# Half sums of weight blocks on VectorE alone, and separate releases of the high and low parts, in an encoder trunk of Strassen-like products

## The chip, the cores and the metric

One core of a Trainium2 chip runs the whole program in one launch. The metric is the device time of one execution in microseconds (us), median of several runs; lower is better.

## The reference

A trunk of two layers over x of shape (1, 256, 2048) in float32. Each layer is a mixer and an MLP, each behind an RMSNorm and with a residual; a last RMSNorm ends it. What bears on this case are the products with the weights:

```python
def sq_relu_mlp(xn, w_up, w_down):            # w_up 2048 x 8192, w_down 8192 x 2048
    return jnp.square(jax.nn.relu(xn @ w_up)) @ w_down

def short_conv_mixer(xn, w_in, conv_w, w_out):    # w_in 2048 x 6144, w_out 2048 x 2048
    b_gate, c_gate, h = jnp.split(xn @ w_in, 3, axis=-1)
    u = c_gate * h
    conv = lax.conv_general_dilated(u, conv_w[:, None, :], ...)   # depthwise, width 3
    return (b_gate * conv) @ w_out

for l in range(2):
    h = h + (diff_hgrn_mixer(...) if l == 0 else short_conv_mixer(...))
    h = h + sq_relu_mlp(rms_norm(h, mlp_norm_g[l]), mlp_w_up[l], mlp_w_down[l])
return rms_norm(h, final_norm_g)
```

Layer 0's mixer is differential attention beside a gated recurrence, with projections of 2048 x 8192 in and 2048 x 2048 out.

## The kernel before, in words

**Number format.** Each float32 operand of a weight product is split in two: a high part in the rounded format that TensorE reads (fp32r), and a low part, the rest. A product is three matmuls: high by high, low by high, high by low. ScalarE makes the high part of the weights, `w_hi` (an ACTIVATE with Copy, L441 and L568), and VectorE the low part, `w_lo` (raw weights minus high part, L452 and L572). One such piece, an *entry*, is two rows of 128 x 512 weights; both `w_hi` and `w_lo` are rings of HALVES = 4 entries, and 1004 entries pass through them.

**The ring's semaphores.** `hi_ready` counts high parts made, `lo_ready` low parts made, `w_used` entries that TensorE is through with: the last matmul of an entry, on its low part, increments it. ScalarE makes entry e when `w_used` says that e - 4 is done (L440, L567), VectorE makes its low part when `hi_ready` says that the high part is there (L451, L571), and TensorE waits for `hi_ready` ahead of an entry's high-part matmuls and for `lo_ready` ahead of its low-part ones.

**Slots and stages.** The work is a row of slots of two entries. The first 80 slots are layer 0's mixer. Then come three stages, MLP 0, the convolution mixer and MLP 1, each with 8 plain slots, rounds of 22 slots (7, 3 and 7 rounds), and 8 slots at its end.

**A round** makes a product of a 2 x 2 block matrix in seven products instead of eight (Strassen's scheme in Winograd's form), P1 to P7, for the next 1024 columns of the up projection; between them stand the eight pieces D0 to D7 of the down projection of what the round before has made. The order is written out: `ROUND = ["P1", "D0", "P5", "D1", "P7", "D2", "P6", "D3", "P3", "D4", "P4", "D5", "P2", "D6", "D7"]`. A P is two slots, four entries of six matmuls each (L1157, L1160 on the high part, L1165 on the low part). A D is one slot, two entries of twelve matmuls each (L471, L473, L480). So each takes 24 matmuls of 512 columns, but a P needs twice as many entries split in that time.

**Weight blocks and half sums.** P1, P3 and P2 take the weight blocks B11, B22 and B21 as they are. P5, P7, P6 and P4 take sums, built up in place: B11 += B12 (P5), B12 += B22 (P7), B11 += B22 (P6), B11 += B21 (P4). A block is 1024 rows by 512 columns and lies in one of three buffers; its two halves (4 x 512 for each partition, 1 MB) are summed apart. `SUMS_DVE` (L82) lists the halves that VectorE sums (L1946, in `block_sum`): both of P5, the first of P7, P6 and P4. The second halves of these three are made by a DMA from SBUF to SBUF that adds to its destination, issued by GpSimd (L893), once the other block has landed and the last reader of the block's old value has its low part. `added` counts its landing, `sums` the halves made by VectorE; ScalarE waits for the one or the other ahead of the high part (L1479 to L1482).

**Order on the engines.** While TensorE is at slot s, ScalarE and VectorE split slot s + 2, after a P also s + 3. In VectorE's loop over `ROUND` (the rounds of `stage`, at the end of the vector block) the order for a P is: split(slot + 2), which is the D behind it; `block_sum` of the next P; split(slot + 3), the first slot of that P; then `hidden_lo` (low part of the hidden activations, L2021) and `combine` (sums of products, L1968), where the round has one. For D1, D3, D5 and D7 `add_scaled` (L1690) adds a column block to the residual. In the convolution's rounds the filter's taps (L1999, L2002) and others stand among them, and `first_u` (L1975) ahead of its first round. ScalarE has beside the splits: copies of products out of PSUM (L1528), ReLU and square (L1499, L1501), and the high part of the hidden activations (L1556).

**SP** issues all weight loads; it reloads a buffer when `lo_ready` says that the last low part was made from it.

Of the kernel before, what the change touches and what calls it, by code (L numbers as in the profile page):

```python
# [46 lines left out]
HALVES = 4  # L47
# [31 lines left out]
SUM_OF = {"P5": ("B11", "B12"), "P7": ("B12", "B22"), "P6": ("B11", "B22"), "P4": ("B11", "B21")}  # L79
SUMS = ["P5", "P7", "P6", "P4"]  # L80

SUMS_DVE = [("P5", 0), ("P5", 1), ("P7", 0), ("P6", 0), ("P4", 0)]  # L82
MLP0_AT = OUT_AT + 16
CONV_AT = MLP0_AT + STAGE_SLOTS[0]
MLP1_AT = CONV_AT + STAGE_SLOTS[1]
# [33 lines left out]
class Steps:  # L119
# [6 lines left out]
    def at(self, name, n):  # L126
        return n * len(self.names) + (self.names.index(name) + 1)
# [16 lines left out]
def build(nc, x, mix_norm_g, mlp_norm_g, final_norm_g, ab_w_in, ab_w_out, diff_lambda, diff_subln_g,  # L144
          hgrn_lb, hgrn_norm_g, conv_w_in, conv_w, conv_w_out, mlp_w_up, mlp_w_down, out):
    with ExitStack() as ctx:
        def sb(name, shape, dt=F32):
            return ctx.enter_context(nc.sbuf_tensor(name, shape, dt))
# [4 lines left out]
        def sem(name):  # L153
            return ctx.enter_context(nc.semaphore(name))
# [7 lines left out]
        w_hi = sb("w_hi", [P, HALVES, 2, 512], F32R)  # L162
# [106 lines left out]
        BANK = {"P1": M[0], "P6": M[0], "P7": M[1], "P4": M[1], "P5": M[2], "P3": M[2], "P2": M[2]}  # L269
# [7 lines left out]
        first_half = sem("first_half")  # L277
        hi_ready = sem("hi_ready")
        lo_ready = sem("lo_ready")
        w_used = sem("w_used")  # L280
        x_first = sem("x_first")
        x_in = [sem(f"x_in{i}") for i in range(CB)]
        mix_rows_in, rows_in = sem("mix_rows_in"), sem("rows_in")
# [15 lines left out]
        s_sum, s_high, s_low = sem("s_sum"), sem("s_high"), sem("s_low")  # L299
        sums = Steps(sem("sums"), [f"{p}{k}" for p, k in SUMS_DVE])  # L300
        added = {p: sem(f"added_{p}") for p in SUMS}
# [76 lines left out]
        def count(scale, const, base, step, i):  # L378

            if isinstance(i, int):  # L380
                return scale * (base + step * i) + const
            return i * (scale * step) + (scale * base + const)
# [42 lines left out]
        def split_hi(eng, base, step, i, ks=(0, 1)):  # L425
            if base >= TOTAL:
                return
            slot = raw_at(base)
            if base == 0:
                eng.wait_ge(first_half, 32)  # L430
            elif 0 in ks:

                eng.wait_ge(landed[slot], landed_at(base, step, i))
            for k in ks:
                if base == 0 and k == 1:
                    eng.wait_ge(landed[0], landed_at(0, 0, 0))
                ring = (2 * base + k) % HALVES
                if 2 * base + k >= HALVES:

                    eng.wait_ge(w_used, count(2, k + 1 - HALVES, base, step, i))  # L440
                nc.scalar.activation(w_hi[:, ring], raw[:, raw_slot(base), 2 * k:2 * k + 2], ACT.Copy  # L441
                                     ).then_inc(hi_ready, 1)

        def split_lo(eng, base, step, i, ks=(0, 1)):
            if base >= TOTAL:
                return
            slot = raw_slot(base)
            for k in ks:
                ring = (2 * base + k) % HALVES

                eng.wait_ge(hi_ready, count(2, k + 1, base, step, i))  # L451
                nc.vector.tensor_tensor(w_lo[:, ring], raw[:, slot, 2 * k:2 * k + 2],  # L452
                                        w_hi[:, ring].bitcast(F32), ALU.subtract
                                        ).then_inc(lo_ready, 1)
# [7 lines left out]
        def multiply(eng, base, step, i, at, hi, lo, kt0, dst, first, last, ks=(0, 1)):  # L462

            for k in ks:
                ring = (2 * base + k) % HALVES
                eng.wait_ge(hi_ready, count(2, k + 1, base, step, i))
                for q in range(2):
                    kt = kt0 + 2 * k + q
                    begin = first and k == ks[0] and q == 0
                    for tt in range(NT):  # L470
                        nc.tensor.matmul(dst[:, tt], at(hi, kt, tt), w_hi[:, ring, q],  # L471
                                         start=begin, stop=False)
                        nc.tensor.matmul(dst[:, tt], at(lo, kt, tt), w_hi[:, ring, q],  # L473
                                         start=False, stop=False)

                eng.wait_ge(lo_ready, count(2, k + 1, base, step, i))
                for q in range(2):
                    end = last and k == ks[-1] and q == 1
                    for tt in range(NT):
                        mm = nc.tensor.matmul(dst[:, tt], at(hi, kt0 + 2 * k + q, tt),  # L480
                                              w_lo[:, ring, q], start=False, stop=end)
                mm.then_inc(w_used, 1)
# [81 lines left out]

        def hi_of(eng, entry, src):
            if entry >= HALVES:
                eng.wait_ge(w_used, entry - HALVES + 1)  # L567
            nc.scalar.activation(w_hi[:, entry % HALVES], src, ACT.Copy).then_inc(hi_ready, 1)  # L568

        def lo_of(eng, entry, src):  # L570
            eng.wait_ge(hi_ready, entry + 1)  # L571
            nc.vector.tensor_tensor(w_lo[:, entry % HALVES], src,  # L572
                                    w_hi[:, entry % HALVES].bitcast(F32), ALU.subtract
                                    ).then_inc(lo_ready, 1)
# [159 lines left out]
        def _(pool):  # L734
# [145 lines left out]
            def stage(st):  # L880
                for r in range(1, STAGE_ROUNDS[st]):
                    for name in ("P7", "P6", "P4"):
                        if (name, 1) in SUMS_DVE:
                            continue
# [53 lines left out]
        def _(pe):  # L938
# [174 lines left out]
            def stage(st):  # L1113
                at, norm, last = STAGE_AT[st], st + 1, STAGE_ROUNDS[st]
                before = [PAIR_L0, PAIR_MLP0, PAIR_CONV][st]

                def product(r, name):
                    n = nth(st, r)
                    if name == "P1" and r > 1:

                        pe.wait_ge(c_made.sem, c_made.at("C22", n - 1))
                        pe.wait_ge(copied.sem, copied.at("C21", n - 1))
                    if name == "P7" and r > 1:

                        pe.wait_ge(c_made.sem, c_made.at("C21", n - 1))
                    if name == "P5" and r > 1:

                        pe.wait_ge(c_made.sem, c_made.at("C11", n - 1))
                    if name == "P6":

                        pe.wait_ge(copied.sem, copied.at("P1", n))
                    if name == "P3":

                        pe.wait_ge(copied.sem, copied.at("C22", n))
                    if name == "P4":

                        pe.wait_ge(c_made.sem, c_made.at("V", n))
                    if name == "P2":

                        pe.wait_ge(c_made.sem, c_made.at("C12", n))  # L1140
                    if r == 1 and name in ("P5", "P7", "P6", "P3"):
                        pe.wait_ge(s_low, 4 * st + ("P5", "P7", "P6", "P3").index(name) + 1)

                    more = name in ("P6", "P3", "P4")
                    hi, lo = form(st, name)
                    at_slot = slot_of(st, r, name)
                    for k in range(4):
                        if k == 2 and r == 1 and name == "P1":
                            if st == CONV:
                                conv_turn("u", 0, 1)  # L1150
                            else:
                                turn(0, "C12")
                        ring = (2 * at_slot + k) % HALVES
                        pe.wait_ge(hi_ready, 2 * at_slot + k + 1)
                        for q in range(2):
                            kt = 2 * k + q
                            nc.tensor.matmul(BANK[name], hi[:, kt], w_hi[:, ring, q],  # L1157
                                             start=kt == 0 and not more, stop=False,
                                             skip_group_check=more)
                            nc.tensor.matmul(BANK[name], lo[:, kt], w_hi[:, ring, q],  # L1160
                                             start=False, stop=False, skip_group_check=more)
                        pe.wait_ge(lo_ready, 2 * at_slot + k + 1)
                        for q in range(2):
                            kt = 2 * k + q
                            mm = nc.tensor.matmul(BANK[name], hi[:, kt], w_lo[:, ring, q],  # L1165
                                                  start=False, stop=kt == 7,
                                                  skip_group_check=more)
                        mm.then_inc(w_used, 1)
# [156 lines left out]
        def _(eng):  # L1325
# [133 lines left out]
            def stage(st):  # L1459
# [3 lines left out]
                def split(slot):  # L1463
# [12 lines left out]
                    else:  # L1476
                        buf = buffer_of(r, BLOCK_OF[name])
                        for k in range(2):
                            if name in SUMS and (name, second) not in SUMS_DVE:  # L1479
                                eng.wait_ge(added[name], 16 * (nth(st, r) + 1))  # L1480
# [730 lines left out]
```

## Time and profile before

| | |
|---|---|
| median of 3 runs | 2250.88 us (2250.88 to 2250.92) |
| the profiled execution | 2250.66 us |
| its span, first to last instruction | 2248.9 us |
| granted TensorE clock, mean | 0.999 of full speed |
| instructions | 28920 |
| HBM read | 422.79 MB, 189 GB/s over the span |

The rows below come from this one execution. A row of a timeline has the start in us, the duration in us, engine, line, operation, what it writes and reads, its form, how many instructions are merged in it, and in brackets the idle time ahead of it with the instruction that ended it. PE is TensorE, PEld its weight loads, DVE VectorE, ACT ScalarE, POOL GpSimd. The duration of a matmul in a row is longer than the step from one to the next, since they overlap. Where VectorE or ScalarE runs without a gap, the next instruction's start lies slightly inside the duration of the one in front; costs are best read from start to start.

### The profile page before, as it was taken

The numbers are of one execution on the slowest core, as the hardware profiler recorded it, in microseconds if no ns is written. First come the engines' busy times: TensorE is split into PE (matmuls) and PEld (weight loads), VectorE is DVE, ScalarE is ACT, GpSimd is POOL, SyncE is SP. The second block draws the span as 40 slices with busy tenths as digits, with TensorE's granted clock in tenths as the row PEclk, the third lists the DMA queues.
The fourth block names the chain that finished last, engine by engine and source line by source line (L and its number), as shares of the span: only waits on it lengthen the run. The fifth ranks groups of instructions, "written<-read, shape, count | busy, mean of one in ns | idle before, by whom it ended". The sixth has DMA issues, their size and how long they took to land.

```text
span 2248.9 us, 28920 instructions
## 1 busy us (share of the span) xinstructions
PE 2232.2 (99%) x10291; PEld 1838.4 (82%) x10291; DVE 1831.8 (81%) x1952; ACT 1338.3 (60%) x1740; POOL 289.5 (13%) x415
## 2 busy tenths in 40 slices
PE   9999999999999999999999999999999999999998
PEld 7888888888788888888888888888888888888887
DVE  5777778866888888888876989886888888888885
ACT  6555555537666666666656566565665665665664
POOL 4444555520000000000000000000000000000000
PEclk9999999999999999999999999999999999999999
DMA  9555555556678678679657878757687787786755
GB/s 266 169 155 162 149 162 156 150 169 223 207 243 263 206 243 266 202 243 270 200 168 242 238 229 240 231 157 252 186 283 199 232 282 201 231 285 200 227 175 176
DMA packets 326401, 479.89 MB, mean 213 GB/s; under 512 B 13930, under 2 KB 145811, under 8 KB 319635
## 3 DMA queue, kind: packets, MB, share of 16 engines
q1 hardware_dynamic: 318322, 423.88, 57.3%
q0 software_dynamic: 7344, 53.48, 12.8%
q8 instruction: 69, 1.13, 0.2%
q10 hardware_dynamic: 624, 1.07, 0.1%
q14 instruction: 42, 0.34, 0.0%
HBM read 422.79 MB, written 2.10 MB: 189 GB/s over the span
## 4 chain that ended last, share of the span: by engine, by line
PE 92%; DVE 5%; ACT 1%; issue 1%; SPq 0%; DMA 0%; POOLq 0%; POOL 0%; ACTq 0%; DVEq 0%
PE pair L471 20%; PE pair L473 20%; PE pair L480 20%; PE m L1165 9%; PE m L1157 9%; PE m L1160 9%; DVE w_lo L572 2%; DVE raw L1946 1%; PE m L1218 1%; PE m L993 1%; PE m L1057 1%; ACT w_hi L568 0%; DVE w_lo L452 0%; PE m L924 0%; PE m L1007 0%
## 5 line engine op out<-in xcount | busy, mean ns | idle before, releaser
L568 ACT ACTIVATE w_hi<-raw 128x1024 fp32r<-128x1024 f32 x796 | 808.6, 1054 | 614.9 <-DVE raw L1946 311.2
L572 DVE TENSOR_TENSOR w_lo<-raw,w_hi 128x1024 fp32r<-128x1024 f32 x796 | 940.2, 1220 | 227.8 <-ACT w_hi L568 224.6
L471 PE MATMUL pair<-w_hi,yT_hi 128*128 128x512 f32 x1264 | 499.6, 395 | 0.0
L473 PE MATMUL pair<-w_hi,yT_lo 128*128 128x512 f32 x1264 | 492.7, 390 | 0.0
L452 DVE TENSOR_TENSOR w_lo<-raw,w_hi 128x1024 fp32r<-128x1024 f32 x208 | 256.2, 1253 | 138.0 <-ACT w_hi L441 136.9
L441 ACT ACTIVATE w_hi<-raw 128x1024 fp32r<-128x1024 f32 x208 | 218.1, 1058 | 246.1 <-PE pair L480 241.3
L480 PE MATMUL pair<-w_lo,yT_hi 128*128 128x512 f32 x1264 | 338.2, 389 | 0.0
L471 PE MATMUL pair<-w_hi,xT_hi 128*128 128x512 f32 x832 | 331.1, 398 | 0.0
L473 PE MATMUL pair<-w_hi,xT_lo 128*128 128x512 f32 x832 | 324.5, 390 | 0.0
L480 PEld LDWEIGHTS pair<-w_lo,yT_hi 128*128 128x128 f32 x1264 | 237.3, 188 | 50.0
L471 PEld LDWEIGHTS pair<-w_hi,yT_hi 128*128 128x128 f32 x1264 | 237.5, 188 | 48.3 <-DVE yT_lo L1840 0.5
L473 PEld LDWEIGHTS pair<-w_hi,yT_lo 128*128 128x128 f32 x1264 | 237.6, 188 | 47.4
L480 PE MATMUL pair<-w_lo,xT_hi 128*128 128x512 f32 x832 | 222.9, 390 | 0.0
L893 POOL DMA_DIRECT2D raw<-raw x51 | 44.4, 871 | 1313.5 <-DVE raw L1946 871.4
L1157 PE MATMUL m<-w_hi,xT_hi 128*128 128x512 f32 x520 | 202.8, 390 | 0.0
L1160 PE MATMUL m<-w_hi,xT_lo 128*128 128x512 f32 x520 | 202.3, 389 | 0.0
L1946 DVE TENSOR_TENSOR raw<-raw 128x2048 f32<-128x2048 f32 x85 | 192.8, 2284 | 0.0
L471 PEld LDWEIGHTS pair<-w_hi,xT_hi 128*128 128x128 f32 x832 | 156.4, 188 | 34.0 <-issue 2.3
L480 PEld LDWEIGHTS pair<-w_lo,xT_hi 128*128 128x128 f32 x832 | 156.1, 188 | 33.3 <-DVE w_lo L572 0.3
L473 PEld LDWEIGHTS pair<-w_hi,xT_lo 128*128 128x128 f32 x832 | 156.5, 188 | 30.5
L1157 PE MATMUL m<-w_hi,tail 128*128 128x512 f32 x408 | 160.1, 392 | 0.9 <-ACT w_hi L568 0.7
L1165 PE MATMUL m<-w_lo,xT_hi 128*128 128x512 f32 x520 | 160.3, 389 | 0.0
(188 smaller groups left out, 2299.3 us busy)
## 6 DMA issues: line engine op xcount, KB each, us to landing
raw<-in_mlp_w_up SPq DMA_DIRECT2D x128, 1024.0 KB, 7.1
raw<-in_mlp_w_down SPq DMA_DIRECT2D x256, 512.0 KB, 6.6
raw<-in_ab_w_in SPq DMA_DIRECT2D x256, 256.0 KB, 4.0
raw<-raw POOLq DMA_DIRECT2D x51, 1024.0 KB, 8.6
raw<-in_conv_w_in SPq DMA_DIRECT2D x32, 1024.0 KB, 6.6
raw<-in_ab_w_out SPq DMA_DIRECT2D x64, 256.0 KB, 4.5
raw<-in_conv_w_in SPq DMA_DIRECT2D x32, 512.0 KB, 5.3
raw<-in_conv_w_out SPq DMA_DIRECT2D x32, 512.0 KB, 5.4
```

The costliest lines, as they stand in the source:

```text
L441: nc.scalar.activation(w_hi[:, ring], raw[:, raw_slot(base), 2 * k:2 * k + 2], ACT.Copy).then_inc(hi_ready, 1)
L452: nc.vector.tensor_tensor(w_lo[:, ring], raw[:, slot, 2 * k:2 * k + 2], w_hi[:, ring].bitcast(F32), ALU.subtract).then_inc(lo_ready, 1)
L471: nc.tensor.matmul(dst[:, tt], at(hi, kt, tt), w_hi[:, ring, q], start=begin, stop=False)
L473: nc.tensor.matmul(dst[:, tt], at(lo, kt, tt), w_hi[:, ring, q], start=False, stop=False)
L480: mm = nc.tensor.matmul(dst[:, tt], at(hi, kt0 + 2 * k + q, tt), w_lo[:, ring, q], start=False, stop=end)
L568: nc.scalar.activation(w_hi[:, entry % HALVES], src, ACT.Copy).then_inc(hi_ready, 1)
L572: nc.vector.tensor_tensor(w_lo[:, entry % HALVES], src, w_hi[:, entry % HALVES].bitcast(F32), ALU.subtract).then_inc(lo_ready, 1)
L893: pool.dma_start(blocks[a][:, 1], blocks[b][:, 1], accum_op=ALU.add).then_inc(added[name], 16)
L1157: nc.tensor.matmul(BANK[name], hi[:, kt], w_hi[:, ring, q], start=kt == 0 and not more, stop=False, skip_group_check=more)
L1160: nc.tensor.matmul(BANK[name], lo[:, kt], w_hi[:, ring, q], start=False, stop=False, skip_group_check=more)
L1165: mm = nc.tensor.matmul(BANK[name], hi[:, kt], w_lo[:, ring, q], start=False, stop=kt == 7, skip_group_check=more)
L1946: nc.vector.tensor_tensor(blocks[a][:, k], blocks[a][:, k], blocks[b][:, k], ALU.add).then_inc(sums.sem, 1)
```

## The change

All eight half sums of a round are made on VectorE: `SUMS_DVE` holds both halves of P5, P7, P6 and P4, the loop of GpSimd skips all of them, and ScalarE waits for `sums` each time. A new semaphore `hi_used` is incremented by the last high-part matmul of an entry. ScalarE makes the high part of entry e when `hi_used` says that the high-part matmuls of e - 4 are done and `lo_ready` that its low part was made (the low part reads `w_hi`); VectorE makes the low part when `w_used` says that e - 4 is done as a whole and `hi_ready` that the high part is there.

```diff
@@ -79,7 +79,7 @@
 SUM_OF = {"P5": ("B11", "B12"), "P7": ("B12", "B22"), "P6": ("B11", "B22"), "P4": ("B11", "B21")}
 SUMS = ["P5", "P7", "P6", "P4"]
 
-SUMS_DVE = [("P5", 0), ("P5", 1), ("P7", 0), ("P6", 0), ("P4", 0)]
+SUMS_DVE = [(name, half) for name in SUMS for half in range(2)]
 MLP0_AT = OUT_AT + 16
 CONV_AT = MLP0_AT + STAGE_SLOTS[0]
 MLP1_AT = CONV_AT + STAGE_SLOTS[1]
@@ -277,7 +277,8 @@
         first_half = sem("first_half")
         hi_ready = sem("hi_ready")
         lo_ready = sem("lo_ready")
-        w_used = sem("w_used")
+
+        hi_used, w_used = sem("hi_used"), sem("w_used")
         x_first = sem("x_first")
         x_in = [sem(f"x_in{i}") for i in range(CB)]
         mix_rows_in, rows_in = sem("mix_rows_in"), sem("rows_in")
@@ -437,7 +438,8 @@
                 ring = (2 * base + k) % HALVES
                 if 2 * base + k >= HALVES:
 
-                    eng.wait_ge(w_used, count(2, k + 1 - HALVES, base, step, i))
+                    eng.wait_ge(hi_used, count(2, k + 1 - HALVES, base, step, i))
+                    eng.wait_ge(lo_ready, count(2, k + 1 - HALVES, base, step, i))
                 nc.scalar.activation(w_hi[:, ring], raw[:, raw_slot(base), 2 * k:2 * k + 2], ACT.Copy
                                      ).then_inc(hi_ready, 1)
 
@@ -448,6 +450,8 @@
             for k in ks:
                 ring = (2 * base + k) % HALVES
 
+                if 2 * base + k >= HALVES:
+                    eng.wait_ge(w_used, count(2, k + 1 - HALVES, base, step, i))
                 eng.wait_ge(hi_ready, count(2, k + 1, base, step, i))
                 nc.vector.tensor_tensor(w_lo[:, ring], raw[:, slot, 2 * k:2 * k + 2],
                                         w_hi[:, ring].bitcast(F32), ALU.subtract
@@ -470,8 +474,9 @@
                     for tt in range(NT):
                         nc.tensor.matmul(dst[:, tt], at(hi, kt, tt), w_hi[:, ring, q],
                                          start=begin, stop=False)
-                        nc.tensor.matmul(dst[:, tt], at(lo, kt, tt), w_hi[:, ring, q],
-                                         start=False, stop=False)
+                        mm = nc.tensor.matmul(dst[:, tt], at(lo, kt, tt), w_hi[:, ring, q],
+                                              start=False, stop=False)
+                mm.then_inc(hi_used, 1)
 
                 eng.wait_ge(lo_ready, count(2, k + 1, base, step, i))
                 for q in range(2):
@@ -564,10 +569,13 @@
 
         def hi_of(eng, entry, src):
             if entry >= HALVES:
+                eng.wait_ge(hi_used, entry - HALVES + 1)
+                eng.wait_ge(lo_ready, entry - HALVES + 1)
+            nc.scalar.activation(w_hi[:, entry % HALVES], src, ACT.Copy).then_inc(hi_ready, 1)
+
+        def lo_of(eng, entry, src):
+            if entry >= HALVES:
                 eng.wait_ge(w_used, entry - HALVES + 1)
-            nc.scalar.activation(w_hi[:, entry % HALVES], src, ACT.Copy).then_inc(hi_ready, 1)
-
-        def lo_of(eng, entry, src):
             eng.wait_ge(hi_ready, entry + 1)
             nc.vector.tensor_tensor(w_lo[:, entry % HALVES], src,
                                     w_hi[:, entry % HALVES].bitcast(F32), ALU.subtract
@@ -1157,8 +1165,9 @@
                             nc.tensor.matmul(BANK[name], hi[:, kt], w_hi[:, ring, q],
                                              start=kt == 0 and not more, stop=False,
                                              skip_group_check=more)
-                            nc.tensor.matmul(BANK[name], lo[:, kt], w_hi[:, ring, q],
-                                             start=False, stop=False, skip_group_check=more)
+                            mm = nc.tensor.matmul(BANK[name], lo[:, kt], w_hi[:, ring, q],
+                                                  start=False, stop=False, skip_group_check=more)
+                        mm.then_inc(hi_used, 1)
                         pe.wait_ge(lo_ready, 2 * at_slot + k + 1)
                         for q in range(2):
                             kt = 2 * k + q
```

## Rows read from the trace of the kernel before

**Rows 1.** The page's busy time, share and instructions of each engine.

```profile
PE 2232.2 (99%) x10291; PEld 1838.4 (82%) x10291; DVE 1831.8 (81%) x1952; ACT 1338.3 (60%) x1740; POOL 289.5 (13%) x415
```

**Rows 2.** The page's chain that ended last, by engine.

```profile
PE 92%; DVE 5%; ACT 1%; issue 1%; SPq 0%; DMA 0%; POOLq 0%; POOL 0%; ACTq 0%; DVEq 0%
```

**Rows 3.** The waits over the whole span: waited for, us in total, times, longest us.

```profile
ACT w_hi L568 <- DVE raw L1946: 311.2, 68, 6.6
ACT w_hi L568 <- PE pair L480: 260.7, 180, 2.1
...
DVE w_lo L572 <- ACT w_hi L568: 224.6, 204, 2.1
...
PEld m L1165 <- DVE w_lo L572: 14.0, 34, 1.3
```

**Rows 4.** One round of MLP 0: busy PE, PEld, DVE, ACT, POOL; clock, DMA.

```profile
1005.14:1089.18 84.04, 84.04 (x377) 68.91 (x376) 72.70 (x67) 52.29 (x60) 2.62 (x3) 1.00 0.78 238
```

**Rows 5.** Timeline of VectorE in the round that begins at 1083.7.

```profile
1085.09 1.23 DVE L572 TENSOR_TENSOR w_lo<-raw,w_hi 128x1024 fp32r<-128x1024 f32 x1 [1.49 <-ACT w_hi L568]
...
1087.55 2.35 DVE L572 TENSOR_TENSOR w_lo<-raw,w_hi 128x1024 fp32r<-128x1024 f32 x2
1089.82 4.49 DVE L1946 TENSOR_TENSOR raw<-raw 128x2048 f32<-128x2048 f32 x2
1094.22 2.35 DVE L572 TENSOR_TENSOR w_lo<-raw,w_hi 128x1024 fp32r<-128x1024 f32 x2
...
1113.29 2.28 DVE L1946 TENSOR_TENSOR raw<-raw 128x2048 f32<-128x2048 f32 x1
1116.70 2.36 DVE L572 TENSOR_TENSOR w_lo<-raw,w_hi 128x1024 fp32r<-128x1024 f32 x2 [1.12 <-ACT w_hi L568]
...
1129.63 1.23 DVE L572 TENSOR_TENSOR w_lo<-raw,w_hi 128x1024 fp32r<-128x1024 f32 x1 [1.42 <-ACT w_hi L568]
```

**Rows 6.** Timeline of ScalarE in the same round.

```profile
1084.00 1.06 ACT L568 ACTIVATE w_hi<-raw 128x1024 fp32r<-128x1024 f32 x1 [1.66 <-PE pair L480]
...
1092.14 2.01 ACT L568 ACTIVATE w_hi<-raw 128x1024 fp32r<-128x1024 f32 x2 [4.36 <-DVE raw L1946]
```

**Rows 7.** Timelines of TensorE: P1 P6 of this round, P6 of two convolution rounds.

```profile
1083.74 0.39 PE L1157 MATMUL m<-w_hi,xT_hi 128*128 128x512 f32 x1
...
1085.10 0.39 PE L1157 MATMUL m<-w_hi,xT_hi 128*128 128x512 f32 x1
...
1117.59 0.40 PE L1160 MATMUL m<-w_hi,tail 128*128 128x512 f32 x1
1117.98 0.73 PE L1165 MATMUL m<-w_lo,tail 128*128 128x512 f32 x2
1118.55 0.40 PE L1157 MATMUL m<-w_hi,tail 128*128 128x512 f32 x1
...
1379.76 0.61 PE L1165 MATMUL m<-w_lo,tail 128*128 128x512 f32 x2
...
1463.58 0.61 PE L1165 MATMUL m<-w_lo,tail 128*128 128x512 f32 x2
```

**Rows 8.** GpSimd's accumulating DMAs, one line of the kernel.

```profile
L893 POOL DMA_DIRECT2D raw<-raw x51: 852/862/1101, 590.6 to 2151.3; - x51
...
DMA to landing us min/median/max: 6.9/8.6/10.8
```

**Rows 9.** Timeline of VectorE at five other places.

```profile
582.42 1.22 DVE L572 TENSOR_TENSOR w_lo<-raw,w_hi 128x1024 fp32r<-128x1024 f32 x1 [2.09 <-ACT w_hi L568]
...
1259.69 1.41 DVE L1975 SCALAR_TENSOR_TENSOR blk<-pair,rstd,blk 128x512 f32<-128x512 f32 x2
...
1377.99 2.36 DVE L572 TENSOR_TENSOR w_lo<-raw,w_hi 128x1024 fp32r<-128x1024 f32 x2 [1.13 <-ACT w_hi L568]
...
1430.13 1.23 DVE L572 TENSOR_TENSOR w_lo<-raw,w_hi 128x1024 fp32r<-128x1024 f32 x1 [0.81 <-ACT w_hi L568]
...
1461.41 2.36 DVE L572 TENSOR_TENSOR w_lo<-raw,w_hi 128x1024 fp32r<-128x1024 f32 x2 [1.13 <-ACT w_hi L568]
```

More of the change, by code:

```diff
@@ L566, in hi_of @@
             if entry >= HALVES:
-                eng.wait_ge(w_used, entry - HALVES + 1)
+                eng.wait_ge(hi_used, entry - HALVES + 1)
+                eng.wait_ge(lo_ready, entry - HALVES + 1)
             nc.scalar.activation(w_hi[:, entry % HALVES], src, ACT.Copy).then_inc(hi_ready, 1)
         def lo_of(eng, entry, src):
+            if entry >= HALVES:
+                eng.wait_ge(w_used, entry - HALVES + 1)
             eng.wait_ge(hi_ready, entry + 1)
```

## The prediction, on record before the change was run

> **What bounds the kernel now.** I read the page's busy shares first: TensorE is busy for 2232.2 of 2248.9 us, VectorE for 1831.8 [rows 1]. The chain that ended last agrees, PE 92%, but it runs over VectorE for 5% [rows 2]. So TensorE is the bound nearly everywhere, and a gain can only come out of those few per cent, while a loss has no floor. The waits then say which engine TensorE meets when it does wait: its weight loads of L1165, the matmuls that read a low part, waited 34 times for a `w_lo` of L572, that is twice in each of the 17 rounds, and no other wait of a round is so regular [rows 3]. ScalarE waits for half sums (311.2 us) and for TensorE (260.7 us), VectorE waits for ScalarE's high parts (224.6 us); none of these stops TensorE by itself.
>
> A round of the MLP stages is 84.04 us, and VectorE is busy for 72.70 us of it [rows 4]. On the sum of work there is room for three more half sums: with three times 2.2 us it is 79.3 us of 84. But the room is not spread evenly. The timeline of VectorE in the round at 1084 us is the view that decides. VectorE comes out of a wait of 1.49 us at 1085.09, and from there until the low parts of P6 at 1116.70 it never waits for TensorE; the only idle time behind the single half sums of P7 and of P6 is 1.12 us each, in which ScalarE makes the high part of the sum that has just ended [rows 5]. TensorE reaches P6 at the same moment: its fourth high-part matmul starts at 1117.59, the next should follow 0.23 us later and starts at 1117.98, when the low part that was begun at 1116.70 is there (1.28 us from start to matmul), and the pair behind takes 0.57 us where such a pair takes 0.45 [rows 7]. So **P6 is late already**: about 0.3 us at its first entry, and 0.4 us with the smaller wait at its third. Everything that makes the chain from 1085.09 to 1116.70 longer goes straight onto TensorE; what is added elsewhere in the round lies beside idle time of VectorE.
>
> **The change, part by part.**
> 1. The second half of P7 and of P6 goes to VectorE, each ahead of the splits of its first half. A half sum alone costs 3.41 us from its start to the start of the next `w_lo` (1113.29 to 1116.70, its wait for the high part included); the two of P5 cost 4.40 us to the same point (1089.82 to 1094.22), since the second sum runs while ScalarE makes the high part [rows 5]. ScalarE starts right behind the first sum, at 1092.14 [rows 6], so nothing waits for it. The price is 4.40 - 3.41 = 0.99 us for P7 and as much for P6, **1.98 us a round**, all of it on the chain to P6.
>
> One rule would make this dearer. The starts of the two sums and the `w_lo` behind them lie 2.20 us apart, while one sum lasts 2.28 us: the next instruction starts inside it [rows 5]. The Trainium skill, page "VectorE: DVE Perf Modes", section "The DRAIN you can't avoid", says that a next operation does not start until the pipe is empty. By that rule a further half would cost 1.15 us, and the total would be some 5 us higher; the trace disagrees, and I go by the rows.
>
> 2. The second half of P4 costs 0.99 us too, but VectorE has caught up with TensorE by then: it stands idle for 1.42 us at 1129.63 [rows 5], ahead of P4's sum, waiting for a high part that waits for TensorE. Taken as nothing, covered by that wait; if the cover is gone it costs at most 0.99 us a round.
>
> 3. The accumulating DMAs go, 51 of them, landing 8.6 us (median) after their issue [rows 8]. ScalarE's list of waits names no landing of theirs, so nothing comes back from there. GpSimd's queue held nothing else in the rounds, and SP's loads wait for the same low parts as before. Taken as nothing; their packets leave the DMA engines, which no engine waits for here.
>
> 4. The separate releases. Before, ScalarE's high part waits until TensorE is through with the whole entry: it starts at 1084.00, 0.26 us after the first matmul of P1 at 1083.74 [rows 6, 7], and the low part can only start after it, at 1085.09 [rows 5]. After, the high part waits for the high-part matmuls alone. The entry in front is one of D7, whose last four matmuls (0.91 us) read the low part, so the high part starts 0.91 us earlier, ends at 1084.15, and the low part starts there: TensorE's full release was at 1084.00. The head of the chain moves by **0.91 us**, and what follows needs only releases that lie earlier (1085.10 plus 0.26 for D0's first, which begins at 1087.55 now). Bounds: no gain, if the second wait and its wake-up eat it, and 1.49 us, the whole wait in front. I take 0.91, by the order of events.
>
> 5. One more increment of a semaphore per entry on TensorE, some 1000 in all, and one more wait per high part and per low part. P1's six matmuls of an entry, with an increment on the last, take 1085.10 - 1083.74 = 1.36 us, 0.227 each: an increment shows no price [rows 7]. Waits already met show none either: the sums wait for two semaphores and follow the `w_lo` in front without a gap [rows 5]. Taken as nothing; 0.02 us for each of some 16 low parts in the chain would add 0.3 us a round.
>
> **The sum.** A round of the MLP stages from the second on: 1.98 - 0.91 = 1.07 us later at P6. VectorE makes the entries behind as fast as before, so TensorE leaves P6 by that much later, and then everything waits on TensorE again, as in the round before: it is paid in every round. Twelve such rounds: 12.8 us. The first round of each MLP stage has its chain from 582.42 on, where ScalarE is late by its own squares and not by a release [rows 9]; no 0.91 there, 2 x 1.98 = 4.0 us. The convolution's first round starts its chain behind `first_u` at 1259.69, which waits for a whole product [rows 9]; I allow 0.2 us, 1.8 us net. Its second is on time now: `w_lo` at 1377.99, plus 1.07, plus 1.28 gives a matmul at 1380.34, where TensorE takes it at 1379.76 now [rows 7, 9]: 0.6 us and the restart of 0.1, 0.7 us. Its third: 1461.41 + 1.98 - 0.81 (its idle time at 1430.13) + 1.28 = 1463.86 against 1463.58 now [rows 7, 9], 0.4 us with the restart. Outside the rounds the earlier release helps where the last head's recurrence leads TensorE, once by about the same 0.9 us: minus 1 us. Together 12.8 + 4.0 + 1.8 + 0.7 + 0.4 - 1 = 18.7 us. The profiled execution took 2250.66 us (span 2248.9), 0.2 us under the median of 2250.88; 2250.7 + 18.7 = **2269 us**, 0.8% slower.
>
> **The rivals.**
> - *The releases buy nothing* (the new wait wakes VectorE as late as the old one). Then 12 x 1.98 + 4.0 + 2.0 + 1.6 + 1.2 = 32.6 us, 2283 us. Against it: at 1084.00 TensorE is done and VectorE stands idle for a high part alone. 8%.
> - *Faster: the head of the chain moves by more than the sums lengthen it.* The place is the wait in front of P1's last low part; the point from which it decides is a move of 1.98 us a round, and at 2.3 us P6 is not late at all. Then 17 x 0.4 and the 1 us outside come back, and the waits of the first rounds: about 10 us, 2241 us. For it: VectorE waited 204 times for L568's high parts, 1.1 us each [rows 3], and each such wait can go. Against it: four entries of ring let VectorE run no further ahead than TensorE's release, and the wait in question is 1.49 us long. 8%.
> - *The two cancel*: a move of 1.5 to 2 us a round, 2248 to 2255 us. 6%.
> - *The increments cost TensorE.* The only delay a row shows between such matmuls is the 0.11 us restart behind a wait [rows 7]; were each of 1000 increments to cost that, it would be 110 us, 2380 us. No row supports it: 2%. The Trainium skill, page "TensorE: Matmul & The Clock Gate", section "The cost: per-tile semaphore tail", says that increments on completion serialize, at 26.3 ns each; that would be an estimated 26 us on top, and the 0.227 us steps of the matmuls that increment now speak against it.
> - *The change doesn't do what it says*: the order in the code puts the second half ahead of the splits as for P5; I see no way, 0%.
>
> **The numbers.** My forecast has 76%. Its own bounds are a move of the chain by 1.49 us (12 x 0.49 + 4.0 + 1.8 - 1, about 11 us in all, 2261) and the few hundredths per wait of step 5 (5 us more, 2274). The range goes on to 2256 below and 2281 above, near the rival without a gain. A measurement of this kernel can tell about 0.2%, 4.5 us. Faster 8%, within 6% (the cancelling case), slower 86% (the forecast, no gain from the releases, the increments).
>
> **What would show it.** VectorE: 136 instructions at L1946 against 85 now, none of L893, pairs of 4.5 us before P7, P6 and P4, no idle time behind a sum; `w_lo` at the head of the chain about 0.9 us after where TensorE's release stood less ScalarE's step. TensorE: a round of about 85.1 us, with a wait of some 1.2 us at P6's first low-part matmul, and P5, P7 and P4 on time. It is wrong if rounds stay at 84 us, if P6 starts without a wait, if the delay sits at P7 or P4, or if matmul steps grow from 0.227 us.

## The result, and the profile after

The changed kernel takes 2266.07 us (median of 4, 2265.85 to 2266.59) against 2250.90 us for the kernel before: ratio 1.0068, 95% interval 1.0053 to 1.0083. That is slower by 15.2 us; 18 us were forecast, in a range of 2256 to 2281 us.

The page of the changed kernel, its busy times and its chain by engine:

```profile
PE 2232.1 (99%) x10291; PEld 1838.2 (81%) x10291; DVE 1936.9 (86%) x2003; ACT 1351.8 (60%) x1740; POOL 247.9 (11%) x364
...
PE 86%; DVE 8%; ACT 3%; issue 2%; POOL 1%; SPq 1%; DMA 0%; ACTq 0%; DVEq 0%; POOLq 0%
```

TensorE's busy time has not moved (2232.1 against 2232.2 us [rows 1]); VectorE has 105 us more, for 51 more instructions. The chain that ended last runs over TensorE for 86% of its length, where it was 92%, and over VectorE for 8% instead of 5% [rows 2]. The waits name the place (waited for: us in total, times, longest us):

```profile
ACT w_hi L574 <- DVE raw L1955: 317.8, 85, 7.7
...
DVE w_lo L580 <- ACT w_hi L574: 138.9, 127, 2.1
...
PEld m L1174 <- DVE w_lo L580: 31.8, 41, 1.4
...
PE m L1174 <- DVE w_lo L580: 17.2, 20, 1.0
```

L1174 is the low-part matmul that was L1165. Its weight loads waited 14.0 us before [rows 3] and wait 31.8 us now, and TensorE itself stands idle for 17.2 us, 20 times: at P6's first low-part matmul in 16 of the 17 rounds, and four times elsewhere, in the first rounds of MLP 0 and MLP 1 (0.56 us each at P7, where TensorE waited 0.56 us at P5 before) and twice in the convolution's rounds (0.29 and 0.49 us). VectorE waits less for ScalarE than before (138.9 against 224.6 us [rows 3]): VectorE is freer in this sense, and it is late all the same.

One round of MLP 0 (busy PE, PEld, DVE, ACT, POOL, with counts):

```profile
1005.00:1090.10 85.10, 84.12 (x378) 68.91 (x377) 78.78 (x70) 53.06 (x61) 0.00 (x0) 1.00 0.60 198
```

A round takes 85.10 us where it took 84.04 [rows 4], and VectorE is busy for 78.8 us of it, so on the sum of its work it still has 6 us to spare. The same round on VectorE's timeline:

```profile
1089.13 1.23 DVE L580 TENSOR_TENSOR w_lo<-raw,w_hi 128x1024 fp32r<-128x1024 f32 x1 [1.49 <-ACT w_hi L574]
...
1091.59 2.35 DVE L580 TENSOR_TENSOR w_lo<-raw,w_hi 128x1024 fp32r<-128x1024 f32 x2
1093.86 4.49 DVE L1955 TENSOR_TENSOR raw<-raw 128x2048 f32<-128x2048 f32 x2
1098.27 2.35 DVE L580 TENSOR_TENSOR w_lo<-raw,w_hi 128x1024 fp32r<-128x1024 f32 x2
...
1105.68 4.49 DVE L1955 TENSOR_TENSOR raw<-raw 128x2048 f32<-128x2048 f32 x2
1110.08 4.62 DVE L580 TENSOR_TENSOR w_lo<-raw,w_hi 128x1024 fp32r<-128x1024 f32 x4
...
1118.21 4.49 DVE L1955 TENSOR_TENSOR raw<-raw 128x2048 f32<-128x2048 f32 x2
1122.61 2.36 DVE L580 TENSOR_TENSOR w_lo<-raw,w_hi 128x1024 fp32r<-128x1024 f32 x2
...
1134.69 1.23 DVE L580 TENSOR_TENSOR w_lo<-raw,w_hi 128x1024 fp32r<-128x1024 f32 x1 [0.58 <-ACT w_hi L574]
```

The reader is to see three things beside [rows 5]. The pairs of 4.49 us stand ahead of P7 (1105.68) and P6 (1118.21) as they stood ahead of P5 alone. There is no bracket from 1091.59 to 1122.61: the idle 1.12 us behind each single sum is filled. And the way from the head of the chain to P6's first low part is 1122.61 - 1089.13 = 33.48 us, where it was 1116.70 - 1085.09 = 31.61. ScalarE's and TensorE's timelines of the same round, the head of the chain and P6:

```profile
1087.97 1.06 ACT L574 ACTIVATE w_hi<-raw 128x1024 fp32r<-128x1024 f32 x1 [1.66 <-PE pair L477]
...
1096.18 2.01 ACT L574 ACTIVATE w_hi<-raw 128x1024 fp32r<-128x1024 f32 x2 [3.97 <-DVE raw L1955]
```

```profile
1088.63 0.39 PE L1165 MATMUL m<-w_hi,xT_hi 128*128 128x512 f32 x1
...
1122.51 0.40 PE L1168 MATMUL m<-w_hi,tail 128*128 128x512 f32 x1
1123.89 0.73 PE L1174 MATMUL m<-w_lo,tail 128*128 128x512 f32 x2 [0.98 <-DVE w_lo L580]
1124.46 0.39 PE L1165 MATMUL m<-w_hi,tail 128*128 128x512 f32 x1
...
1126.76 0.74 PE L1174 MATMUL m<-w_lo,tail 128*128 128x512 f32 x2
1127.34 0.40 PE L1165 MATMUL m<-w_hi,tail 128*128 128x512 f32 x1
```

ScalarE starts the high part 0.66 us ahead of P1's first matmul (1087.97 against 1088.63); before it started 0.26 us behind it [rows 6, 7]. That is a move of 0.92 us. VectorE's low part follows 0.50 us after that matmul instead of 1.35: the head of the chain has moved by 0.85 us. The 0.07 us between the two lie behind ScalarE: its high part ends 0.10 us before the low part starts (1087.97 + 1.06 to 1089.13), where it was 0.03 us (1084.00 + 1.06 to 1085.09 [rows 5, 6]). At P6 the matmul due 0.23 us after 1122.51 starts at 1123.89, 1.15 us late, and the third entry is late by 0.1 us as before (0.58 us from 1126.76 to 1127.34).

To see where the 15.6 us between the spans arise, lay the same matmul of the two traces side by side. The kernel before, P6's first low-part matmul in the first round of MLP 0 and in the last round of MLP 1, and P1's first of MLP 0:

```profile
577.75 0.39 PE L1157 MATMUL m<-w_hi,xT_hi 128*128 128x512 f32 x1
...
613.68 0.50 PE L1165 MATMUL m<-w_lo,tail 128*128 128x512 f32 x1
...
2146.78 0.72 PE L1165 MATMUL m<-w_lo,tail 128*128 128x512 f32 x2
```

The changed kernel, the same three, and between them P6 of the last round of MLP 0 (above, 1123.89) and of the second and third convolution rounds:

```profile
576.54 0.39 PE L1165 MATMUL m<-w_hi,xT_hi 128*128 128x512 f32 x1
...
613.42 0.73 PE L1174 MATMUL m<-w_lo,tail 128*128 128x512 f32 x2 [0.99 <-DVE w_lo L580]
...
1387.72 0.74 PE L1174 MATMUL m<-w_lo,tail 128*128 128x512 f32 x2 [0.49 <-DVE w_lo L580]
...
1472.05 0.74 PE L1174 MATMUL m<-w_lo,tail 128*128 128x512 f32 x2
...
2162.32 0.73 PE L1174 MATMUL m<-w_lo,tail 128*128 128x512 f32 x2 [0.98 <-DVE w_lo L580]
```

The changed kernel enters the rounds 1.21 us early (576.54 against 577.75): the earlier release pays in the mixer. It is still 0.26 us early at the first P6, 5.91 us late at the seventh (1123.89 against 1117.98 [rows 7]), which is 1.03 us a round; 7.96 and 8.47 us late at P6 of the second and third convolution rounds (1379.76 and 1463.58 [rows 7]), and 15.54 us at the last P6.

### The profile page after: what moved, and what is told of

Same layout as the page of the kernel before. It is cut to its first block, busy times and chain, and to the rows that moved or that the text cites. A ratio compares the mean times of both kernels' runs of the same rounds, so it can differ in the third digit from the quotient of the medians.

```text
span 2264.5 us, 29990 instructions
## 1 busy us (share of the span) xinstructions
PE 2232.1 (99%) x10291; PEld 1838.2 (81%) x10291; DVE 1936.9 (86%) x2003; ACT 1351.8 (60%) x1740; POOL 247.9 (11%) x364
## 3 DMA queue, kind: packets, MB, share of 16 engines
q8 instruction: 69, 1.13, 0.2%
## 4 chain that ended last, share of the span: by engine, by line
PE 86%; DVE 8%; ACT 3%; issue 2%; POOL 1%; SPq 1%; DMA 0%; ACTq 0%; DVEq 0%; POOLq 0%
PE pair L475 19%; PE pair L477 19%; PE pair L485 19%; PE m L1174 8%; PE m L1168 8%; PE m L1165 8%; DVE w_lo L580 4%; DVE raw L1955 2%; ACT w_hi L574 2%; PE m L1001 1%; PE m L1227 1%; PE m L1065 1%; DVE h L1699 1%; PE m L932 0%; SPq L413 0%
## 5 line engine op out<-in xcount | busy, mean ns | idle before, releaser
L580 DVE TENSOR_TENSOR w_lo<-raw,w_hi 128x1024 fp32r<-128x1024 f32 x796 | 937.6, 1220 | 140.7 <-ACT w_hi L574 138.9
L1955 DVE TENSOR_TENSOR raw<-raw 128x2048 f32<-128x2048 f32 x136 | 305.1, 2285 | 0.0
L1165 PE MATMUL m<-w_hi,xT_hi 128*128 128x512 f32 x520 | 202.8, 390 | 0.0
L1165 PE MATMUL m<-w_hi,tail 128*128 128x512 f32 x408 | 160.6, 394 | 0.8 <-ACT w_hi L574 0.6
L1174 PE MATMUL m<-w_lo,xT_hi 128*128 128x512 f32 x520 | 160.3, 390 | 0.0
L1168 PE MATMUL m<-w_hi,tail 128*128 128x512 f32 x408 | 159.2, 390 | 0.0
```

The lines of the kernel that those rows point to most:

```text
L580: nc.vector.tensor_tensor(w_lo[:, entry % HALVES], src, w_hi[:, entry % HALVES].bitcast(F32), ALU.subtract).then_inc(lo_ready, 1)
L1165: nc.tensor.matmul(BANK[name], hi[:, kt], w_hi[:, ring, q], start=kt == 0 and not more, stop=False, skip_group_check=more)
L1168: mm = nc.tensor.matmul(BANK[name], lo[:, kt], w_hi[:, ring, q], start=False, stop=False, skip_group_check=more)
L1955: nc.vector.tensor_tensor(blocks[a][:, k], blocks[a][:, k], blocks[b][:, k], ALU.add).then_inc(sums.sem, 1)
```

## The experiments

Their ratios are to runs of the kernel before on the same chip. The round given for each is the mean over MLP 0 and MLP 1 from the second on, by TensorE's first transposes behind P1, start to start.

| kernel | median us | ratio, 95% interval | a round, us |
|---|---|---|---|
| before | 2250.4 to 2250.9 | | 84.04 |
| the changed kernel | 2266.07 | 1.0068 [1.0053, 1.0083] | 85.09 |
| separate releases, five sums | 2239.88 | 0.9954 [0.994, 0.9967] | 83.53 |
| one release, eight sums | 2282.98 | 1.0144 [1.0128, 1.0159] | 85.90 |
| changed, P4's half by DMA | 2265.25 | 1.0068 [1.0052, 1.0083] | 85.05 |
| changed, old release at the head | 2281.21 | 1.0137 [1.0121, 1.0152] | 85.96 |
| changed, new release at the head alone | 2270.67 | 1.0091 [1.0076, 1.0107] | 85.09 |
| before, with the increments | 2250.38 | 0.9999 [0.999, 1.0008] | 84.03 |
| releases and P6's half | 2251.47 | 1.0004 [0.9994, 1.0013] | 84.26 |
| releases and P4's half | 2239.35 | 0.995 [0.9935, 0.9965] | 83.53 |
| changed, one addition moved | 2250.53 | 1.0001 [0.9992, 1.001] | 83.96 |
| releases, five sums, addition moved | 2238.11 | 0.9945 [0.9931, 0.9958] | 83.53 |

**The two halves of the change, alone.** First the releases without the sums:

```diff
-SUMS_DVE = [(name, half) for name in SUMS for half in range(2)]
+SUMS_DVE = [("P5", 0), ("P5", 1), ("P7", 0), ("P6", 0), ("P4", 0)]
```

> The separate releases with the half sums as before (five on VectorE, three by accumulating DMAs). My theory: the head of VectorE's chain in each round moves about 0.9 us earlier and nothing is added to it, so P6 is on time again and the 0.4 us a round, the waits at P5 of the first rounds and 1.2 us in the mixer come back: rounds of 83.6 us, 2240 us in all (2238 to 2243). Rival, the releases are worth something only where sums are added behind them: 2250 us. Rival, the added increments and waits cost time by themselves: above 2251 us.

2239.88 us, rounds of 83.53 us. TensorE at P6 of one round (the two rows are due 0.23 us apart), and its transposes of two successive rounds:

```profile
861.72 0.39 PE L1168 MATMUL m<-w_hi,tail 128*128 128x512 f32 x1
861.94 0.61 PE L1174 MATMUL m<-w_lo,tail 128*128 128x512 f32 x2
...
1000.43 0.60 PE L1227 MATMUL m<-ident,blk 128*128 128x128 f32 x4
...
1083.96 0.60 PE L1227 MATMUL m<-ident,blk 128*128 128x128 f32 x4
```

P6 is on time, so 83.53 us is what a round costs with TensorE never waiting there, and the kernel before was late by 84.04 - 83.53 = 0.51 us a round. The releases are a gain of 10.5 us by themselves, 12 x 0.51 = 6.1 us of it in the twelve later rounds of the MLP stages, and the sums turned it into a loss. TensorE's busy time is 2222.7 us here against 2232.2 us before, for the same matmuls: a matmul's row (0.39 us) is longer than the step to the next (0.23 us), so a delay of a tenth or two does not show as idle time. In [rows 4] TensorE is busy for all 84.04 us of a round in which P6 is late. TensorE's busy share is 99% in all three kernels; what a round loses is seen in the steps from start to start.

Then the kernel before with the sums alone:

```diff
-SUMS_DVE = [("P5", 0), ("P5", 1), ("P7", 0), ("P6", 0), ("P4", 0)]
+SUMS_DVE = [(name, half) for name in SUMS for half in range(2)]
```

> All eight half sums on VectorE with the one release of before. My theory: the chain to P6 is longer by 1.98 us and its head has not moved, so a round takes about 86.0 us and the whole 2283 us (2280 to 2286), about 17 us more than the changed kernel. Rival, the releases bought nothing: 2266 us, as the changed kernel.

2282.98 us. Two successive rounds' transposes:

```profile
1014.34 0.60 PE L1218 MATMUL m<-ident,blk 128*128 128x128 f32 x4
...
1100.22 0.60 PE L1218 MATMUL m<-ident,blk 128*128 128x128 f32 x4
```

A round is 85.88 us, 1.84 us more than before. That is the 1.98 us of the two sums less 0.12 us, which the kernel before loses between P7's low parts (its four `w_lo` behind P7's single sum take 4.74 us, and the same four 4.62 us in the changed kernel, at 1110.08 above). The kernel before, there:

```profile
1105.05 4.74 DVE L572 TENSOR_TENSOR w_lo<-raw,w_hi 128x1024 fp32r<-128x1024 f32 x4 [1.13 <-ACT w_hi L568]
```

The rival in which the releases buy nothing is out: they are worth 17 us under the sums.

**Load or place.** One third of the new work back to the DMA, the third that is not on the chain to P6:

```diff
-SUMS_DVE = [(name, half) for name in SUMS for half in range(2)]
+SUMS_DVE = [("P5", 0), ("P5", 1), ("P7", 0), ("P7", 1), ("P6", 0), ("P6", 1), ("P4", 0)]
```

> The changed kernel, with the second half sum of P4 given back to an accumulating DMA; those of P7 and P6 stay on VectorE. My theory (only what lies on the chain to P6 costs): 2266 us as the changed kernel, within 1 us, rounds of 85.1 us. Rival, the loss comes from VectorE's total load: a third of the sums' cost goes, 2257 to 2261 us.

2265.25 us, rounds of 85.05: 0.8 us comes back, nothing like the third that load would give, though VectorE has 33 us less to do (1903.9 us busy). The mirror image has the P4 half alone on VectorE beside the releases:

```diff
-SUMS_DVE = [(name, half) for name in SUMS for half in range(2)]
+SUMS_DVE = [("P5", 0), ("P5", 1), ("P7", 0), ("P6", 0), ("P4", 0), ("P4", 1)]
```

> Separate releases, and beside the five sums of before only P4's second half on VectorE. My theory: it lies beside a wait of VectorE, 2239.9 us as with the releases alone, within 1 us. Rival, the cost goes by load: 2248.5 us.

2239.35 us and the same round of 83.53: P4's half costs nothing, as step 2 had it. And P6's half alone:

```diff
-SUMS_DVE = [(name, half) for name in SUMS for half in range(2)]
+SUMS_DVE = [("P5", 0), ("P5", 1), ("P7", 0), ("P6", 0), ("P6", 1), ("P4", 0)]
```

> Separate releases, and beside the five sums of before only P6's second half on VectorE. My theory: P6 is about 0.6 us ahead of need with the releases alone, so 0.99 us more makes it 0.3 to 0.4 us late, as it was before the change: rounds of 84.0 us, 2247 to 2249 us. Rival, the cost goes by load, a third of the 26 us between the changed kernel and the one with the releases alone: also 2248 to 2249 us for this one, but then 2248.5 us for P4's half alone too.

2251.47 us, rounds of 84.26: 2.5 to 4.5 us above what I expected, and outside both theories' numbers. The round is 0.22 us longer than that of the kernel before (84.04), which I had expected it to match. The parts that the other runs gave account for it, put together after the result: P6's half 0.99, less 0.85 for the head, plus 0.07 for P7's sum, which has stayed single (below, under the hardware), make 0.21. I had set P6's lead with the releases alone at 0.6 us; by these parts it is an estimated 0.85 - 0.51 - 2 x 0.07 = 0.2 us. So the cost of a half goes by its place: 0.73 us for P6's (84.26 - 83.53), 0.79 for P7's on top (85.05 - 84.26), 0.04 or less for P4's, against 0.5 us for each if load were the cause.

**Which of the releases.** The changed kernel, with the old wait at 34 of the 1004 entries:

```diff
+        def at_head(entry):
+            slot = entry // 2
+            return any(slot == slot_of(st, r, "P1") + 1 for st in range(3)
+                       for r in range(1, STAGE_ROUNDS[st]))
+
         def hi_of(eng, entry, src):
-            if entry >= HALVES:
+            if at_head(entry):
+                eng.wait_ge(w_used, entry - HALVES + 1)
+            elif entry >= HALVES:
                 eng.wait_ge(hi_used, entry - HALVES + 1)
                 eng.wait_ge(lo_ready, entry - HALVES + 1)
```

> The changed kernel, where ScalarE waits for the whole entry again, but only for the two entries of P1's second slot in each round, 34 of 1004. My theory: these stand at the head of the chain and carry nearly all of the gain of the releases; without them a round is 0.85 us longer, 2279 us in all (2276 to 2281). Rival, the gain is spread over all entries: 2267 us.

2281.21 us; VectorE at the head of the chain and at P6, and TensorE at P7:

```profile
1095.56 1.23 DVE L587 TENSOR_TENSOR w_lo<-raw,w_hi 128x1024 fp32r<-128x1024 f32 x1 [1.50 <-ACT w_hi L581]
...
1098.02 2.35 DVE L587 TENSOR_TENSOR w_lo<-raw,w_hi 128x1024 fp32r<-128x1024 f32 x2
...
1129.05 1.22 DVE L587 TENSOR_TENSOR w_lo<-raw,w_hi 128x1024 fp32r<-128x1024 f32 x1
```

```profile
1117.79 0.74 PE L1181 MATMUL m<-w_lo,tail 128*128 128x512 f32 x2 [0.32 <-DVE w_lo L587]
```

Two waits of a round hold the whole gain of the releases, 0.87 us (85.96 less 85.09), close to the 0.85 us by which the head moved; the chain from 1095.56 to 1129.05 has its 33.49 us as in the changed kernel, and begins later. P7 is late now as well (its first low part at 1117.79, with an idle TensorE in front). The total came out 0.2 us above the span that I gave. And the other way round, the new wait at these entries alone, in `hi_of` with the two branches exchanged and the old wait in `split_hi`:

```diff
-                    eng.wait_ge(hi_used, count(2, k + 1 - HALVES, base, step, i))
-                    eng.wait_ge(lo_ready, count(2, k + 1 - HALVES, base, step, i))
+                    eng.wait_ge(w_used, count(2, k + 1 - HALVES, base, step, i))
```

> The changed kernel, where ScalarE waits for the high-part matmuls alone only for the two entries of P1's second slot in each round, and for the whole entry everywhere else. My theory: nearly all that the releases give in the rounds comes from these 34 entries, rounds of 85.1 to 85.3 us; what they gave in the mixer and at the ends of stages (1.6 us) goes: 2268 us (2267 to 2271). Rival, the releases work by their number: 2281 us, as with the old release at the head.

2270.67 us with rounds of 85.09: in the steady rounds the 34 entries carry all of it, and the other 970 give the remaining 4.6 us outside them. I had expected 1.6 us for these. The two traces are 1.7 us apart when the rounds of MLP 0 begin and still 1.7 at its seventh round, but 3.9 from the second round of MLP 1 on, so more than half of it arises in and around the convolution's rounds; which waits do it there was not looked into.

**The price of the increments.** The kernel before, with `hi_used` incremented and nobody waiting for it:

```diff
-                        nc.tensor.matmul(dst[:, tt], at(lo, kt, tt), w_hi[:, ring, q],
-                                         start=False, stop=False)
+                        mm = nc.tensor.matmul(dst[:, tt], at(lo, kt, tt), w_hi[:, ring, q],
+                                              start=False, stop=False)
+                mm.then_inc(hi_used, 1)
...
+                        mm.then_inc(hi_used, 1)
```

> The kernel before with hi_used incremented by every entry's last high-part matmul and no engine waiting for it. My theory: an increment costs TensorE nothing, 2250.9 us, within 0.5 us. Rival, increments serialize with the matmuls: 26 us more, or 110 us by the restart of 0.11 us.

2250.38 against 2250.65 us of the kernel before on that chip: no cost.

**The chain made shorter elsewhere.** If the length of VectorE's way to P6 is what counts, then any instruction taken off it pays for the sums, though VectorE does as much as before. In the rounds of the MLP stages (not the convolution's), the addition for D1 can wait, since the place of its product is written again only by D4:

```diff
-                        if name in ("D1", "D3", "D5", "D7"):
+                        if name == "D3":
+                            add_scaled(0, rstd2[:, norm], slot_of(st, r, "D1"), 0, 0)
+                        if name in ("D3", "D5", "D7"):
                             add_scaled(int(name[1]) // 2, rstd2[:, norm], slot, 0, 0)
```

> The changed kernel, where in the MLP rounds VectorE adds the product of D1 to the residual (1.32 us, now between the low parts of P7 and of D2) only at D3, ahead of D3's own; the same instructions, all eight sums on VectorE. My theory (the loss is the length of the chain to P6, 85.10 less 83.53 us with the releases alone, and not VectorE's load): the chain is 1.32 us shorter, rounds of 83.8 us, 14 of them, 2248 us (2246 to 2250). Rival, VectorE's total load is the limit: 2266 us, since the load is the same.

2250.53 us, rounds of 83.94 to 84.01: 15.5 us come back in one move of 1.32 us a round, which the load theory excludes (VectorE is busy for 1936.5 us, against 1936.9). VectorE, and TensorE at P6's third entry:

```profile
846.39 4.48 DVE L1955 TENSOR_TENSOR raw<-raw 128x2048 f32<-128x2048 f32 x2
850.79 6.90 DVE L580 TENSOR_TENSOR w_lo<-raw,w_hi 128x1024 fp32r<-128x1024 f32 x6
857.61 4.49 DVE L1955 TENSOR_TENSOR raw<-raw 128x2048 f32<-128x2048 f32 x2
862.01 2.35 DVE L580 TENSOR_TENSOR w_lo<-raw,w_hi 128x1024 fp32r<-128x1024 f32 x2
```

```profile
863.36 0.64 PE L1174 MATMUL m<-w_lo,tail 128*128 128x512 f32 x2
...
866.15 0.74 PE L1174 MATMUL m<-w_lo,tail 128*128 128x512 f32 x2
866.74 0.40 PE L1165 MATMUL m<-w_hi,tail 128*128 128x512 f32 x1
```

Six low parts follow P7's pair without the addition, and the first matmul on P6's low part comes on time. What is left of the lateness sits at P6's third entry, 0.59 us between 866.15 and 866.74 where 0.45 is due, and a like one at P4, to which the addition has moved nearer; the total is 0.5 us above the upper end of what I gave. With the releases alone:

> The separate releases with five half sums on VectorE, and D1's addition moved to D3 as well. My theory: P6 is late only in the first round of each MLP stage there (about 0.7 us each by the steps of TensorE), so little is left to gain: 2238.5 us (2237.5 to 2239.9). Rival, the addition moved makes D4 or P3 late: above 2241 us.

2238.11 us (the edits of the first experiment and of this one), the fastest of all: 0.9945 [0.9931, 0.9958] of the kernel before.

## Why the prediction was right, point by point

- *What bounds the kernel*: shown. From the second round of the MLP stages on the loss sits at one place a round, P6's first low-part matmul, and VectorE's total load does not go with it: rounds of 85.05 and 85.09 us with 33 us of work between the kernels, of 83.96 and 85.09 us with none. Two readings were off. P6's lateness cost 0.51 us a round, not 0.4. And the 34 waits of [rows 3] are not two in each of the 17 rounds: 28 lie in the MLP stages' rounds, two at each P6, two more at P5 of their first rounds, and the other four in the convolution's first and third rounds, none of them at P6 of its second or third.
- *Step 1, the sums, 1.98 us a round*: 1.84 to 1.87 measured. Per half the price was right (4.40 less 3.41, seen again from 1105.68 to 1110.08 and from 1118.21 to 1122.61); I overlooked that the second half also fills a wait of 0.12 us behind P7.
- *Step 2, P4 for nothing*: right, and by both experiments.
- *Step 3, the DMAs for nothing*: nothing contradicts it, but no run took the DMAs out by themselves. DMA share of the round fell from 0.78 to 0.60, and the rounds are explained without them.
- *Step 4, the head moves by 0.91 us*: 0.85 measured, 0.92 at ScalarE and 0.07 lost before VectorE starts. The single place named for it holds it all in the steady rounds.
- *Step 5, increments and met waits for nothing*: right for the increments. For the waits only as long as they are met when they are reached.
- *The sum*. Twelve rounds: 12.4 us (6 x 1.03 and 6 x 1.04) for 12.8. That this term came out so close is in part luck: steps 1 and 4 were each too large, by about 0.1 us of cost and 0.06 us of gain, and the two partly cancel. The convolution's: 1.3 + 0.75 + 0.5 = 2.6 for 2.9. Outside the rounds -1.2 for -1. **The term that was mis-sized is the first rounds of the MLP stages: 4.0 us forecast, 0.95 + 0.85 = 1.8 measured.** I had written that ScalarE is late there by its own squares and not by a release. But the high part that it makes ahead of the squares waits for TensorE, and the squares with it:

```profile
575.88 1.06 ACT L574 ACTIVATE w_hi<-raw 128x1024 fp32r<-128x1024 f32 x1 [1.66 <-PE pair L477]
...
579.15 1.99 ACT L574 ACTIVATE w_hi<-raw 128x1024 fp32r<-128x1024 f32 x2
...
580.32 1.23 DVE L580 TENSOR_TENSOR w_lo<-raw,w_hi 128x1024 fp32r<-128x1024 f32 x1 [2.05 <-ACT w_hi L574]
```

ScalarE begins this high part 0.66 us before P1's first matmul at 576.54; VectorE's `w_lo` follows 3.78 us after that matmul, where it stood 582.42 - 577.75 = 4.67 us after it [rows 9]. The head moves by 0.89 us here too. A wait with the program's own work in front of it still hangs on the release ahead of that work.
- *The rivals*. "The releases buy nothing" gave 2283 us, and the kernel in which they are absent took 2282.98; so its price was right and its premise wrong. The faster one needed the head to move 2 us.
- *The two rules that were weighed*. The starts of the new pairs and the `w_lo` behind them lie 2.20 us apart for operations of 2.28 us. The Trainium skill, page "VectorE: DVE Perf Modes", section "The DRAIN you can't avoid", says that the next operation does not start until the pipe is empty, and the trace disagrees with that sentence again; the section goes on that an operation which is not held starts earlier, and the rows fit that. One more increment for each of 1004 entries changed the time by -0.3 us (2250.38 against 2250.65). The Trainium skill, page "TensorE: Matmul & The Clock Gate", section "The cost: per-tile semaphore tail", has 26.3 ns per increment, for tiles that each increment; of the estimated 26 us that this figure would make here, nothing showed.

## What to carry to other kernels

Price a change of an engine that has room to spare not by its busy share but by the unbroken run of work that ends at the bound engine's next need: here 1.87 us added on that run cost 1.0 us a round after 0.85 us was taken off its head, while 2.2 us of work a few slots later cost nothing. Find the head of the run, the last wait ahead of it: two of 44 waits in a round were worth as much as all of them. And when a change joins two edits, time each alone; here a gain of 10.5 us was hidden under a loss.

## What the runs showed of the hardware that was not expected

A second wait on VectorE's low part showed no price where both waits were met on arrival: four low parts in a row take 4.62 us with it (1110.08 above) and without. Where the low part has to wait for ScalarE, it starts about 0.07 us later than before. With the releases alone VectorE's low part behind a single sum starts 3.48 us after the sum:

```profile
856.70 2.29 DVE L1955 TENSOR_TENSOR raw<-raw 128x2048 f32<-128x2048 f32 x1
860.18 2.36 DVE L580 TENSOR_TENSOR w_lo<-raw,w_hi 128x1024 fp32r<-128x1024 f32 x2 [1.20 <-ACT w_hi L574]
```

It was 3.41 us from 1113.29 to 1116.70 [rows 5]; ScalarE starts 0.03 to 0.04 us behind the sum in both. The idle time behind a single sum has grown from 1.12 or 1.13 to 1.20 us in the kernels with the additional wait on the low part. The head of the chain shows the same: 0.10 us from ScalarE's end to VectorE's start with that wait, also with the old release at the head, and 0.03 to 0.04 us in the kernel before and in the one with the sums alone. And the two kernels with eight sums and the old release at the head, one with the additional wait and one without, take rounds of 85.96 and 85.90 us. That the extra 0.07 us comes from a wait that now stands as an instruction of its own ahead of the operation fits all this, but was not tried apart. It is part of why P6's half cost more than expected.
